# A decoder layer in float32 on one core: the input projection as three fp32r products, Q^T and K^T kept in DRAM until the heads run

### What does this kernel compute?

```python
z = rms_norm(h, ln1) @ w_in            # (1024 x 1024) @ (1024 x 1440), float32
a = mla_attention(z[..., :384], z[..., 384:640], z[..., 640:672], ...)   # 8 heads, q and k of 96 columns
g = spatial_gating(z[..., 672:1184], ...)
s = s5_mixer(z[..., 1184:], ...)
h = h + mix @ w_out                    # mix: the three outputs, each rms-normed
h = h + hierarchical_moe(rms_norm(h, ln2), ...)
h = h + sigmoid(h @ w_pg + b_pg) * (p @ w_ple)

def mla_attention(z_q, z_kv, k_rope, ...):
    q = rms_norm(rms_norm(z_q, g_cq) @ w_uq per head)      # then rotated
    k = rms_norm([rms_norm(z_kv, g_ckv) @ w_ukv, k_rope])  # then rotated
    softmax(causal(q k^T * scale)) @ v, in blocks of 128 queries
```

### What does the change do?

The slices of w_in now land in the region that later holds Q^T and K^T. ScalarE writes the fp32r high part of w_in times ln1, VectorE the rest as a second fp32r array; the same is done for the flipped x (high part by ScalarE, rest by VectorE), without ln1. Every product of z becomes three: high by high, high by low, low by high. As the weights occupy the place of Q^T and K^T, these are staged per tile, written to DRAM for tiles 0 to 6, and read back per head once the projection is over; tile 7 is written to its place directly, and each head's first scores wait for that head's two loads.

```diff
@@ -90,6 +90,7 @@
         ys_d = dram("ys_scratch", [SSM, LC, NC])
         xs_d = dram("xs_scratch", [SSM, LC, NC])
         xf_d = dram("xf_scratch", [S, D])
+        qk_d = dram("qk_scratch", [2, H, QK, S])
 
         tok_d = dram("tok_scratch", [E * S, 1])
         y_d = dram("y_scratch", [2 * S, D])
@@ -97,6 +98,8 @@
         pT_d = dram("pT_scratch", [P, NT // 2 * PLE])
 
 
+        with nc.sbuf_tensor("R1_r", [P, KD * COLS], fp32r) as R1_r:
+            pass
         R1 = sb("R1", [P, KD * COLS])
 
 
@@ -143,8 +146,11 @@
         V = RQKV[:, 16384:20480].rearrange("p (t c) -> p t c", t=NT)
         ZG = R3[:, 4096:8192].rearrange("p (t c) -> p t c", t=NT)
         xt = [R3[:, 0:1024], R3[:, 1024:2048]]
-        xT = [R3[:, 2048:3072], R3[:, 3072:4096]]
-        win = R1[:, :].rearrange("p (k n) -> p k n", k=KD)
+        xT_hi = [R3_r[:, 2048:3072], R3_r[:, 3072:4096]]
+        xT_lo = [RQKV_r[:, a:a + D] for a in (11520, 12544)]
+        win, win_lo = [r[:, 0:KD * COLS].rearrange("p (k n) -> p k n", k=KD) for r in (RQKV, RQKV_r)]
+        win_hi = R1_r[:, :].rearrange("p (k n) -> p k n", k=KD)
+        stage = [RQKV[0:QK, a:a + D].rearrange("p (h c) -> p h c", h=H) for a in (13568, 14592)]
         a2 = [0]
 
         def in2(n):
@@ -167,9 +173,10 @@
         tB = PS[:, 5:7, :].rearrange("p b n -> p (b n)")
         qp = PS[:, 5:7, 0:384]
 
+        head_loaded = [sem("head_loaded%d" % h_) for h_ in range(H)]
         signals("a", (
             "ident", "x_loaded0", "x_loaded1", "ln1_loaded", "ln1_psum", "rows_loaded", "rows_psum", "vecs", "tables_loaded", "wu_loaded",
-            "x_psum", "xT", "x_square", "x_rstd", "z_psum", "z", "c_square", "c", "c_psum", "cT",
+            "x_psum", "x_hi", "xT", "win_hi", "win_lo", "qk_stored0", "qk_stored1", "x_square", "x_rstd", "z_psum", "z", "c_square", "c", "c_psum", "cT",
             "q_psum", "kv_psum", "q_square", "q_scaled", "k_square", "k_scaled", "v", "qn", "kn", "qT_psum", "kT_psum", "qT", "kT",
             "zg", "gelu", "zs_stored0", "zs_stored1", "dve", "pool", "tril", "k_stat", "q_stat", "x_rms", "c_rms", "q_rms", "k_rms") +
                 tuple("win_loaded%d" % k for k in range(KD)))
@@ -214,6 +221,16 @@
                         sp.dma_start(xt[t % 2], x[t * P:(t + 1) * P, :]).then_inc(s["x_loaded%d" % (t % 2)], 16)
                     sp.wait_ge(s["z"], 3 * (t - 1))
                     sp.dma_start(zs_d[(t - 2) * P:(t - 1) * P, :], z[t % 2][:, O_SSM:COLS]).then_inc(s["zs_stored%d" % (t % 2)], 16)
+                    if t >= 3:
+                        for i_, name in ((0, "qT"), (1, "kT")):
+                            sp.wait_ge(s[name], t - 2)
+                            sp.dma_start(qk_d[i_, :, :, (t - 3) * P:(t - 2) * P].rearrange("h c p -> c h p"), stage[i_]).then_inc(s["qk_stored%d" % i_], 16)
+                sp.wait_ge(s["z_psum"], 3 * NT)
+                for i_ in range(2):
+                    sp.wait_ge(s["qk_stored%d" % i_], 16 * (NT - 1))
+                for h_ in range(H):
+                    for i_, dst in ((0, QT), (1, KT)):
+                        sp.dma_start(dst[0:QK, h_, 0:(NT - 1) * P], qk_d[i_, h_, :, 0:(NT - 1) * P]).then_inc(head_loaded[h_], 16)
                 for u in range(2):
                     sp.wait_ge(s["zs_stored%d" % u], 16 * (NT // 2))
 
@@ -296,11 +313,38 @@
 
                 def t_out(t, psum, ready, dst, done):
                     act.wait_ge(s[ready], t + 1)
-                    act.activation(dst[0:QK, :, t * P:(t + 1) * P], tA[0:QK, :].rearrange("p (h c) -> p h c", h=H),
-                                   ACT.Copy).then_inc(s[done], 1)
+                    i_ = ("qT", "kT").index(done)
+                    if t < NT - 1:
+                        if t >= 1:
+                            act.wait_ge(s["qk_stored%d" % i_], 16 * t)
+                        out_ = stage[i_]
+                    else:
+                        for u in range(2):
+                            act.wait_ge(s["qk_stored%d" % u], 16 * (NT - 1))
+                        out_ = dst[0:QK, :, t * P:(t + 1) * P]
+                    act.activation(out_, tA[0:QK, :].rearrange("p (h c) -> p h c", h=H), ACT.Copy).then_inc(s[done], 1)
+
+                def x_high(t):
+                    act.wait_ge(s["x_psum"], t + 1)
+                    if t >= 2:
+                        act.wait_ge(s["z_psum"], 3 * (t - 1))
+                    act.activation(xT_hi[t % 2], tA, ACT.Copy).then_inc(s["x_hi"], 1)
+
+                def win_high(k):
+                    act.wait_ge(s["win_loaded%d" % k], 16)
+                    act.activation(win_hi[:, k, :], win[:, k, :], ACT.Copy, scale=vec("ln1")[:, k:k + 1]).then_inc(s["win_hi"], 1)
 
                 act.wait_ge(s["pool"], 1)
+                x_high(0)
+                act.wait_ge(s["vecs"], 1)
+                for k in range(2):
+                    win_high(k)
                 x_square(0)
+                for k in range(2, KD // 2 + 1):
+                    win_high(k)
+                x_high(1)
+                for k in range(KD // 2 + 1, KD):
+                    win_high(k)
                 for c in range(3):
                     z_out(0, c)
                 x_square(1)
@@ -321,6 +365,8 @@
                     if t + 1 < NT:
                         z_out(t + 1, 0)
                         z_out(t + 1, 1)
+                    if t + 2 < NT:
+                        x_high(t + 2)
                     heads(t)
                     if t + 1 < NT:
                         z_out(t + 1, 2)
@@ -337,16 +383,28 @@
                 link(dve, "vecs", dve.tensor_copy(vecs[:, 0:KD], PS[:, 7, 0:KD]))
 
                 def x_out(t):
-                    dve.wait_ge(s["x_psum"], t + 1)
-                    if t >= 2:
-                        dve.wait_ge(s["z_psum"], 3 * (t - 1))
-                    dve.tensor_tensor(xT[t % 2].rearrange("p (k c) -> p k c", k=KD), tA.rearrange("p (k c) -> p k c", k=KD),
-                                      vec("ln1").unsqueeze(2).broadcast_to((P, KD, P)), ALU.mult).then_inc(s["xT"], 1)
+                    dve.wait_ge(s["x_hi"], t + 1)
+                    dve.tensor_tensor(xT_lo[t % 2], tA, xT_hi[t % 2].bitcast(fp32), ALU.subtract).then_inc(s["xT"], 1)
                     dve.wait_ge(s["x_rms"], t + 1)
                     dve.reciprocal(stat[:, 8 + t:9 + t], stat[:, 8 + t:9 + t]).then_inc(s["x_rstd"], 1)
 
-                x_out(0)
-                x_out(1)
+                def win_low(k):
+                    dve.wait_ge(s["win_hi"], k + 1)
+                    dve.scalar_tensor_tensor(win_lo[:, k, :], win[:, k, :], vec("ln1")[:, k:k + 1], win_hi[:, k, :].bitcast(fp32),
+                                             ALU.mult, ALU.subtract).then_inc(s["win_lo"], 1)
+
+                dve.wait_ge(s["x_hi"], 1)
+                dve.tensor_tensor(xT_lo[0], tA, xT_hi[0].bitcast(fp32), ALU.subtract).then_inc(s["xT"], 1)
+                for k in range(KD // 2 + 1):
+                    win_low(k)
+                dve.wait_ge(s["x_rms"], 1)
+                dve.reciprocal(stat[:, 8:9], stat[:, 8:9]).then_inc(s["x_rstd"], 1)
+                dve.wait_ge(s["x_hi"], 2)
+                dve.tensor_tensor(xT_lo[1], tA, xT_hi[1].bitcast(fp32), ALU.subtract).then_inc(s["xT"], 1)
+                for k in range(KD // 2 + 1, KD):
+                    win_low(k)
+                dve.wait_ge(s["x_rms"], 2)
+                dve.reciprocal(stat[:, 9:10], stat[:, 9:10]).then_inc(s["x_rstd"], 1)
                 dve.wait_ge(s["rows_psum"], 1)
                 link(dve, "vecs", dve.tensor_copy(vecs[:, KD:], PS[:, 7, KD:NROWS]))
                 for t in range(NT):
@@ -410,6 +468,13 @@
                         last = pe.transpose(tA[:, k * P:(k + 1) * P], xt[t % 2][:, k * P:(k + 1) * P], ident[:, :])
                     last.then_inc(s["x_psum"], 1)
 
+                def z_product(t, c, k):
+                    hi, lo = [x_[t % 2][:, k * P:(k + 1) * P] for x_ in (xT_hi, xT_lo)]
+                    cc = slice(c * ZC, (c + 1) * ZC)
+                    pe.matmul(zp[c], hi, win_hi[:, k, cc], start=k == 0, stop=False)
+                    pe.matmul(zp[c], hi, win_lo[:, k, cc], start=False, stop=False)
+                    return pe.matmul(zp[c], lo, win_hi[:, k, cc], start=False, stop=k == KD - 1)
+
                 def z_mm(t, c):
                     if c == 0:
                         pe.wait_ge(s["xT"], t + 1)
@@ -419,8 +484,7 @@
                     if t >= 1:
                         pe.wait_ge(s["z"], 3 * (t - 1) + c + 1)
                     for k in range(KD):
-                        last = pe.matmul(zp[c], xT[t % 2][:, k * P:(k + 1) * P], win[:, k, c * ZC:(c + 1) * ZC],
-                                         start=k == 0, stop=k == KD - 1)
+                        last = z_product(t, c, k)
                     last.then_inc(s["z_psum"], 1)
 
                 def head_T(t, src, ready, psum):
@@ -432,10 +496,10 @@
                 x_in(0)
                 pe.wait_ge(s["xT"], 1)
```

(8 more changed lines are left out.)

### What did one profiled run look like?

The page is one execution under the profiler, slowest core; times in us unless marked ns, Lnnn a source line. Parts: engine busy times, 40 slices in busy tenths (PEclk is TensorE's granted clock), DMA queues, the critical chain, the costliest instruction groups (busy, mean ns, idle before and its releaser), DMA issues.

```text
span 1166.4 us, 13512 instructions
## 1 busy us (share of the span) xinstructions
PE 1030.8 (88%) x4782; PEld 749.2 (64%) x4782; DVE 695.3 (60%) x1098; ACT 505.2 (43%) x722; POOL 319.5 (27%) x496
## 2 busy tenths in 40 slices
PE   7999999976998998666988966999999999997997
PEld 4555555534766767544777734887777777755885
DVE  0222222225777786754566455988888888864563
ACT  1333223224332334044222135887788888752111
POOL 0122333332739993100011122322222442210000
PEclk9999999987998999787999997999999999997999
DMA  9000000001010001727000295999999999864421
GB/s 346 27 23 22 24 23 5 5 4 19 1 38 1 1 2 55 165 73 245 37 37 19 106 340 165 348 368 370 353 356 365 358 361 379 312 254 181 166 105 55
DMA packets 72027, 178.27 MB, mean 153 GB/s; under 512 B 22563, under 2 KB 30822, under 8 KB 71942
## 3 DMA queue, kind: packets, MB, share of 16 engines
q1 hardware_dynamic: 54448, 155.14, 37.4%
q0 software_dynamic: 9776, 16.94, 4.0%
q10 hardware_dynamic: 7734, 5.31, 1.8%
HBM read 162.46 MB, written 31.07 MB: 166 GB/s over the span
## 4 chain that ended last, share of the span: by engine, by line
PE 30%; DMA 13%; DVE 6%; issue 3%; ACT 2%; POOL 0%; SPq 0%; POOLq 0%; DVEq 0%; ACTq 0%
DMA RQKV<-in_w_dram 5%; PE PS L1738 4%; PE PS L1740 4%; PE PS L1739 4%; PE PS L1993 3%; PE PS L1994 3%; PE PS L1995 3%; DMA R<-in_w_dram 3%; PE PS L1465 2%; PE PS L1466 2%; DMA R<-xf_scratch,sm 2%; PE PS L1467 2%; DMA y_scratch<-R,sm 2%; PE PS L1733 1%; PE PS L1440 1%
## 5 line engine op out<-in xcount | busy, mean ns | idle before, releaser
L422 PE MATMUL PS<-R 128*128 128x480 f32 x336 | 138.7, 567 | 0.0
L1608 POOL DMA_INDIRECT y_scratch<-R,sm x32 | 47.6, 1487 | 223.9 <-ACT R L1625 216.7
L422 PEld LDWEIGHTS PS<-R 128*128 128x128 f32 x336 | 62.9, 190 | 66.1 <-issue 66.1
L704 ACT ACTIVATE R<-PS,small 128x128 f32<-128x128 f32 (+7 forms) x64 | 47.4, 740 | 118.8 <-DVE small L722 106.8
L774 PE MATMUL PS<-RQKV 96*128 96x512 f32 (+3 forms) x192 | 76.2, 508 | 2.1 <-PEq L80 2.1
L799 PE MATMUL PS<-RQKV,R 128*128 128x128 f32 x576 | 76.8, 280 | 1.2 <-DVE R L750 1.2
L1740 PE MATMUL PS<-R_r 128*128 128x512 f32 x192 | 76.1, 397 | 0.0
L1740 PE MATMUL PS<-RQKV_r,R_r 128*128 128x512 f32 x192 | 75.2, 392 | 0.0
L799 PEld LDWEIGHTS PS<-RQKV,R 128*128 128x128 f32 x576 | 71.4, 197 | 1.6 <-issue 1.4
L185 POOL TENSOR_TENSOR R<-R,small 128x768 f32<-128x768 f32 x15 | 27.1, 1809 | 159.3 <-DVE R L373 158.8
L1465 PE MATMUL PS<-RQKV_r 128*128 128x512 f32 x128 | 53.6, 419 | 14.6 <-DVE R L1375 12.6
(11 more groups left out here) (397 smaller groups left out, 2520.5 us busy)
## 6 DMA issues: line engine op xcount, KB each, us to landing
RQKV<-in_w_dram SPq DMA_DIRECT2D x84, 512.0 KB, 7.1
R<-in_w_dram SPq DMA_DIRECT2D x44, 512.0 KB, 6.8
RQKV<-in_w_dram SPq DMA_DIRECT2D x21, 1024.0 KB, 14.6
R<-in_w_dram SPq DMA_DIRECT2D x11, 1024.0 KB, 14.8
R<-in_x_dram SPq DMA_DIRECT2D x16, 512.0 KB, 5.1
RQKV<-y_scratch SPq DMA_DIRECT2D x16, 512.0 KB, 5.7
R<-in_w_in_dram SPq DMA_DIRECT2D x8, 720.0 KB, 10.8
R<-in_w_out_dram SPq DMA_DIRECT2D x4, 1024.0 KB, 12.0
```

The costliest lines, as they stand in the source:

```text
L422: last = pe.matmul(zp[c], xT[t % 2][:, k * P:(k + 1) * P], win[:, k, c * ZC:(c + 1) * ZC], start=k == 0, stop=k == KD - 1)
```

### How fast was the old version?

| | |
|---|---|
| time, median of three | 1168.07 us |
| the profiled execution: its own time, its span | 1168.18 us, 1166.4 us |
| TensorE busy | 1030.8 us (88% of the span) |
| VectorE, ScalarE, GpSimd busy | 695.3, 505.2, 319.5 us |
| float32 products of z, tiles 1 to 7 (z_mm) | 138.7 us busy, 336 records |
| first product of tile 0 | 8.19 us |
| end of tile 6's last copy of K^T | 250.3 us |
| granted clock over the span | 0.956 |

### What was expected?

The prediction took TensorE to bound the stretch where the change acts. From 1168 us it subtracted 19 saved, added 17 for tile 0 and 1 to 2 for clock and waits: 1168 us, range 1159 to 1177.

### Did it help?

The kernel now needs 1.4% more time.

The changed kernel took 1185.63 us (median of four runs, 1184.96 to 1186.62) beside 1167.78 us for the kernel before on the same chip: a ratio of 1.0144, with a 95% interval of 1.0127 to 1.0162. It is slower, by 1.4%. In a second measurement it took 1181.39 us beside 1170.04 (1.0105, 1.0084 to 1.0125). The ratios are the recorded ones and can differ by 0.1% from the quotient of two medians. The profiled execution spans 1183.0 us against 1166.4.

What follows compares the result with a forecast made beforehand.

Steps and rivals of the forecast that it cites:

- TensorE bounds the stretch: From 100 to 150 us, where the change acts, TensorE is busy for 49.32 of 50 us at full granted clock.
- A group of 480 columns takes 5.2 to 5.3 us in fp32r: Tiles after tile 0: 24 fp32r records a group, about 0.22 us apart, against 6.60 us in float32; saves 1.35 us.
- The third group's saving is lost: Each later tile: q transposes after the third group already wait 0.69 us for GpSimd's rotation, so its 1.35 us is lost.
- 19 us kept over seven tiles: Seven later tiles: two of three groups each keep a saving of 1.35 us, 2 x 1.35 x 7 = 19 us.
- the strongest way to the slower side: TensorE at the lower clock at the start, and two-microsecond gaps per tile lowering it again: adds 8 us, 1176 us.
- 1 or 2 us for clock and waits: Whole kernel: an allowance of 1 to 2 us added in the sum for clock and waits.
- Tile 0 ends 17 us later: Tile 0: products, now behind ScalarE's loads and conversions, end at 47.8 us, or 49 to 51, instead of 31.4.
- The round trip is off the path: Head 0's scores start some 25 us after tile 6's K^T, enough for its store and head 0's loads.

### Why was the prediction wrong?

I predicted 1168 us, no change, in a range of 1159 to 1177. The kernel took 1185.63 us beside 1167.78 (1.0144), and 1181.39 beside 1170.04 (1.0105) in a repeat: slower, outside the range. The main cause is the late end of tile 0. Everything of tile 0 now stands behind ScalarE, which is stuck in issuing small loads until 21.4 us. With six of those loads moved to the sync engine's queue, the changed kernel took 1166.18 us, the time of the kernel before (0.9986, 0.9970 to 1.0002); the same move in the kernel before gave 0.9989 (0.9976 to 1.0002). The forecast had this cause, at 17 us for the measured 21.5, and balanced it against a gain of 19 us over the later tiles, of which 11.2 came.

**TensorE bounds the stretch: right before, no longer after.** From 100 to 150 us it was busy for 49.3 of 50 us, and is now busy for 46.1 of 50, with 24.3 us of idle time in tile 0 besides.

**A group of 480 columns takes 5.2 to 5.3 us in fp32r: right; what it saves was mis-sized.** A tile's products of z are three such groups. From one start to the next a group takes 5.32 us, with products 0.22 us apart. I set against it the 6.60 us that the row of a float32 group spans. That is with the tail which the next work overlaps; from start to start (183.81 to 190.25) it is 6.44. The saving is 1.12 us and not 1.35.

**The third group's saving is lost: right.** GpSimd's rotation of q, which TensorE waits for behind that group, ends no earlier, and the wait before the flip of q grew from 0.69 to 1.93 us.

**19 us kept over seven tiles: wrong, 11.2.** This is the step of the sum that failed most. The first group of tile 1 gained 1.2 us, and from tile 0's flip of latents to tile 7's it was 10.0. At full clock six tiles gain 2.4 us each instead of 2.7 (together 2.0 less). The last gains 0.4 instead of 1.35, since a wait of 3.67 us for GpSimd's rotation of k stands in both kernels there. Most of the rest, 4.6 us, is the clock: at three tiles it fell after the new 1.93 us gap, the next group started its first nine products 0.40 us apart, and the tile took 29.8 us instead of 28.3. With those gaps filled by idle transposes, tile 0 to tile 7 took 196.2 us instead of 201.2, and the kernel 1177.38. I had named this clock as a part of the strongest way to the slower side, at 8 us together with a slow start, but the sum holds only 1 or 2 us for clock and waits.

**Tile 0 ends 17 us later: 21.5.** The conversions were sized well (1.42 us on ScalarE for the estimated 1.45, 1.66 on VectorE for 1.6). TensorE came out of both of its waits at the lower clock, for 12 products each (0.40 us apart instead of 0.22): 2 us up to the flip of tile 1, 2 more at the end. The forecast allowed 1 to 3 us for this, at the end alone, and its 17 took less than 1. With the six loads moved ScalarE is free at 7.2 us, and the flip of tile 0's latents is still 4.6 us late instead of 20.3. So 15.7 us are the wait for ScalarE's queue; the rest is the preparation, in which TensorE waits 4.16 us before the sixth slice of w_in, with the loads moved as without.

**The round trip is off the path: right up to the scores.** Writing Q^T and K^T to DRAM and reading them back, added alone to the kernel before, left the scores where they were (273.75 us against 273.69 in the float32 kernel with the loads moved). In total it cost 2.7 us (1.0023, 1.0006 to 1.0040), which the forecast had not.

The steps to the first scores add up: 20.3 later, 10.0 won over the tiles, 2.1 over the tail behind them (24.7 us against 26.8), so 8.2 later. Those 2.1 us are no gain of the change: float32 kernels show 24.6 us there too, fp32r ones 26.9. The medians say 17.9 us in all, and 11.4 in the repeat. Between the scores and the end, the changed kernel had 899.0 and 894.4 us in two profiles, the kernel before 890.5, and two float32 variants 894.9 and 896.0. So a part of the difference behind the scores is the scatter of single executions, and some 3 us are the round trip. The two measurements of the same kernel differ by more than their intervals; what makes that difference stays open.

With the loads moved and the gaps filled together, the changed kernel took 1161.40 us beside 1170.04 (0.9932, 0.9914 to 0.9949), faster than the kernel before: the late start and the clock behind the gaps are what held it back.

### What carries over to other kernels?

A faster form of a product pays only for the instances whose cover nobody needs. Before its saving is counted at every instance, find which of them hide another engine's chain, and count gaps that open there twice, since TensorE may come out of them at its lower clock. And when the new form makes the first tile need another engine, look at what that engine's queue does at the start: moving six small loads off it was worth more here (14 to 18 us, by the ratios to the kernel before) than all that the new products saved over seven tiles (11 us).

### What did the runs show of the hardware?

The same gap of 1.93 us, at every tile, lowered the clock at every second tile only: 0.81 granted from 137 to 146 us, the two levels of 1.2 and 2.4 GHz mixed, and 1.00 from 167 to 174. Tiles of 28.3 and 29.8 us alternate; with the six loads moved, four of seven tiles were long, the first two in a row. A gap of 0.33 us never lowered it, in seven tiles, nor did the 0.69 us of the kernel before. The Trainium skill (TensorE: Matmul & The Clock Gate, Part 1, "What's actually happening") says that "the default state is throttled, and activity releases the throttle", and that the stretches in which activity is judged run free of the kernel. The traces agree with the first: adding 98 idle transposes made the stage 5.0 us shorter. That equal gaps lowered the clock at one tile and not at the next fits the second, which no run here tests.

The issue of one small load, a row of 96 elements spread over all partitions, held ScalarE for 13.97 us while the weights were loading (12.77 us in the kernel before); on the sync engine's queue another small load of that set took 9.84 us. What makes the issue so long was not tested. It counts as idle time of the engine that issues, 21.38 us of it here before ScalarE's first instruction, and no row of its busy time shows it.
